# A decoder trunk on one core: attention steps with VectorE's order, POOL's share and the residual tail rearranged

## The chip, the core and the metric

The kernel runs on one NeuronCore of a Trainium2 chip, as one launch. The metric is the device time in microseconds (us) of one execution; the time of a kernel is the median of its runs. TensorE (PE) does the matmuls into eight PSUM banks, VectorE (DVE), ScalarE (ACT) and GpSimd (POOL) the work between them, and SyncE (SP) issues the loads. The engines run their own instruction streams in order and meet at semaphores, all written out by hand.

## What is computed

A trunk of two layers on one sequence of 512 tokens of width 1024, all in float32. Each layer is a half-step SwiGLU FFN, a token mixer, and another FFN. The change lies in the mixer of the even layer and in the residual add behind it. Cut to that:

```python
def dilated_pool_mixer(xn, rel_bias, w_in, q_gain, k_gain, pool_w, pool_scale, w_out):
    proj = xn @ w_in                      # 1024 -> q, k, v, u of 512 each
    q, k, v, u = jnp.split(proj, ...)
    q = rms_norm(heads(q), q_gain) * HEAD_DIM_A ** -0.5     # 8 heads of 64
    k = rms_norm(heads(k), k_gain)
    # three dilated windows with one shared bias, joined by their log-sum-exps
    attn = ...
    pooled = multi_scale_pool(u, pool_w, pool_scale)        # 4 groups of 128
    return jnp.concatenate([attn, pooled], -1) @ w_out

x = x + 0.5 * swiglu(rms_norm(x, g[0]), ...)
x = x + dilated_pool_mixer(rms_norm(x, g[1]), ...)
x = x + 0.5 * swiglu(rms_norm(x, g[2]), ...)
```

The kernel joins the three windows in one table of log counts added to the bias, so that attention is one causal softmax over 512 keys.

## The kernel before, in words

Activations lie with features on the partitions: X is 8 tiles of 128 features by 512 tokens. A weight unit is 128 x 1024 numbers: SP loads it into RAW[j], one of four slots; ScalarE copies its high part to HI[j] (L819), and VectorE subtracts it to get LO[j] (L1113, `split_unit`). A product is three matmuls of 512 columns: HI by the high part of the activations, HI by their low part, LO by the high part (L432 to L434 for whole units, L584 to L586 for half units). A unit of 8 products is 24 matmuls into one bank. `bank_free` counts the banks that VectorE has emptied, `lo_ready` the units that are split, `unit_done` the units whose matmuls are done; SP loads a slot again when its last unit is done.

**The projection** is 16 units: 0 to 7 are q and k, 8 to 11 are u (the pooling part), 12 to 15 are v (N_V is unit 12). `project(n)` on VectorE (L1177) scales a bank out. Behind unit 8 the squares of q and k are summed by head (`square_rows`, L516), ScalarE and VectorE make the reciprocal roots, and `spread(n)` (two matmuls, L528 and L529) spreads them over a bank, from which `norm_rows(n)` on VectorE (L1170) scales q and k. Here four spreads come behind unit 10, four behind unit 11, and unit 12 follows. POOL forms the windows of the pooling means (`pool_group`, L1473 to L1480).

**The attention steps** are 16, `STEPS` = four pairs of heads (hp) by four blocks of 128 queries (i). In step st TensorE does `scores(st)` (L553, two halves, banks 0 and 1), then whatever fills the time, then `turn(st - 1)` (transposes of the probabilities, L630, banks 2 and 3) and `values(st - 2)` (L646, bank 6 or 7). The fillers are half units of the v projection (`value_chunk`, steps 0 to 5, all in bank 5), transposes of v (`turn_values`, L569, bank 4), pooling matmuls (L576, bank 7), `pooled_chunk` (the output projection's pooled half, 12 matmuls, banks 5 and 4 in turn, steps 6 to 13), and from step 16 on `attended_chunk` (its attended half, eight chunks of 12 matmuls, nine of which need the first three head pairs and three the last). VectorE's chain in a step is `shifted` (L1204: adds the bias and takes the extreme), ScalarE's exponentials (L895), and `normed` (L1214 and L1219), in this order of VectorE:

```python
for st in range(NS):
    shifted(st)
    if st in (2, 4, 6): project(12 + st // 2)
    ...pool_lo of a group, pooled(m) of the last step's chunk
    if st in SPLIT_AT: split_unit(SPLIT_AT[st])
    if st in ATTN_AT: attended(ATTN_AT[st])
    normed(st)
```

`attended(hp)` splits the finished bank of a head pair: ScalarE copies its high part (L911), VectorE subtracts (L1231), one step after the last values. ScalarE runs exponentials, the HI copy, `attended`, then `turned(st - 1)` (L906: the transposed probabilities out of the bank).

**The tail.** For each of 8 tiles VectorE adds the bank to X (L1258), ScalarE scales the tile to XH (L826, `gain_tile`) and squares it (L831), VectorE makes XL (L1121, `new_x_tile`), and POOL sums the squares (L1446, L1448). After each second tile comes a split for the FFN that follows. TensorE's first FFN unit takes the tiles one by one as XL becomes ready, then comes `norm(2)` (L460: the sum over features), from which the next reciprocal root is made.

Of the kernel before, what the change touches and what calls it, by code (L numbers as in the profile page):

```python
# [30 lines left out]
P = 128  # L31
# [106 lines left out]
def trunk(nc, xT, par_d, cst_d, hot_d, relb_d, w3_d, wgr_d, poolw_d, pick_d, gu_d, down_d, down2_d, ein_d, eout_d,  # L138
          oin_d, oout_d, skew_d, out_d):
    ctx = ExitStack()  # L140
    with ctx:
# [154 lines left out]
        MIX_AT = {6 + m: m for m in range(8)}  # L296
        SPLIT_AT = {1 + 2 * n: N_POOL + n for n in range(8)}
        ATTN_AT = {4 * hp + 6: hp for hp in range(HA // 2)}
        ATTN_BANK = (0, 1, 2, 3, 5, 6, 7, 4)
# [117 lines left out]
        def _(pe):  # L417
# [86 lines left out]
            def even_mixer():  # L504
# [15 lines left out]
                def spread(n):  # L520

                    m = (4, 5, 6, 7, 0, 1, 2, 3)[n]
# [3 lines left out]
                    if n >= 4:  # L526
                        pe.wait_ge(qk_normed, n - 3)
                    pe.matmul(PS[4 + n % 4][:], PICKR[:, m * P:m * P + P], ROWH[:], start=True, stop=False)  # L528
                    pe.matmul(PS[4 + n % 4][:], PICKR[:, m * P:m * P + P], ROWL[:], start=False,  # L529
# [5 lines left out]
                unit(q0 + 2, 2, KX, xh, xl)  # L535
                for n in range(4):
                    spread(n)
                unit(q0 + 2, 3, KX, xh, xl)
                for n in range(4, 8):
                    spread(n)  # L540
                unit(q0 + 3, 0, KX, xh, xl)

                def scores(st):
                    hp, i = STEPS[st]
                    n = (i + 1) * P
                    if st == 0:
                        pe.wait_ge(qk_normed, 8)
                        pe.wait_ge(bank_free, N_V + 5)
# [7 lines left out]
                def value_chunk(m, c):  # L556

                    if c == 0:
                        pe.wait_ge(lo_ready, N_V + m + 1)
                        if m > 1:  # L560
                            pe.wait_ge(bank_free, N_V + m - 1 + 5)
                    products(m, 5, list(range(KX)), 4 * c, 4 * c + 4, xh, xl)

                def turn_values(m):
                    pe.wait_ge(bank_free, N_V + m + 5)
                    if m:
                        pe.wait_ge(v_ready, m)
                    for j in range(TT):
# [3 lines left out]
                def pool_group(g):  # L572
                    pe.wait_ge(diff_ready, g + 1)
                    if g:
                        pe.wait_ge(pool_lo, g)
                    pe.matmul(PS[7][:], POOLW[:, g, :], U[:, g, PAD:], start=True,  # L576
# [27 lines left out]
                def attended_chunk(m, k0, k1):  # L604
                    n = N_ATTN + m // 2
                    if k0 == 0:
                        pe.wait_ge(lo_ready, n + 1)
                        if m < 2:
                            pe.wait_ge(s_shift, 2 * NS - 1 + m)
                        elif m < 4:  # L610
                            pe.wait_ge(pt_ready, 2 * NS - 1 + m - 2)
                        if m == 0:
                            pe.wait_ge(attn_lo, 3)
                    if k1 == 4 and m == 0:
                        pe.wait_ge(attn_lo, 4)
                    if m == 4:
                        pe.wait_ge(half_free, 4)
                    if m == 7:
                        pe.wait_ge(bank_free, N_POOL + 3 + 5)
# [14 lines left out]
                def values(st):  # L634
                    hp, i = STEPS[st]
                    pe.wait_ge(pt_ready, 2 * st + 2)
                    if i == 0:
                        pe.wait_ge(v_ready, hp + 1)
# [977 lines left out]
```

## Time and profile before

| what | us |
|---|---|
| median of 3 runs (lowest, highest) | 2071.19 (2069.89, 2072.99) |
| the profiled execution: its time, its span | 2072.75, 2071.0 |
| PE busy in the span | 2031.7 (98%) |
| VectorE, ScalarE, POOL busy | 898.3, 726.7, 437.1 |
| mean granted clock of TensorE | 0.995 |
| the projection, attention steps and tail of the even mixer | from about 380 to 587 |

Matmuls are pipelined: one of 512 columns is shown with 0.39 us but starts 0.23 us after the one before. Idle time is told as time before an instruction, with the instruction that ended it. The attention steps run from 461 to 553 us of the span, the tail from 553 to 587.

### The profile page before, as it was taken

The page shows a single profiled execution, that of the slowest core. Times are in us where ns is not written, and L with a number is a line of the kernel's source. Part 1 is how long each engine was busy: PE and PEld are TensorE (multiplying, and loading weights), DVE is VectorE, ACT ScalarE, POOL GpSimd, SP SyncE. Part 2 cuts the span into 40 slices and gives each one's busy share as a digit, 9 for nine tenths or more (in the row PEclk, how much of TensorE's full clock was granted, in tenths as well). Part 3 has the DMA queues.
Part 4 walks back from the last instruction along what each step waited for, and adds up shares of the span by engine and source line. Part 5 has one row for each costly group of instructions (what it writes and reads, how often), then busy time and mean ns, then how long its engine had stood idle before and what let it go on. Part 6 is the DMA issues. An engine that isn't in the chain of part 4 may idle for free.

```text
span 2071.0 us, 23006 instructions
## 1 busy us (share of the span) xinstructions
PE 2031.7 (98%) x9098; PEld 1643.8 (79%) x9098; DVE 898.3 (43%) x1076; ACT 726.7 (35%) x990; POOL 437.1 (21%) x350
## 2 busy tenths in 40 slices
PE   8999999999999999999999999999998999999999
PEld 6888888866778888888888888877776788888887
DVE  6333333545543333344333334783467744333333
ACT  5323233425443232234323223554545333223231
POOL 1202112140022021122202112254034512102010
PEclk9999999999999999999999999999998999999999
DMA  4333324421123333333233333322200223333333
GB/s 174 102 92 101 93 91 136 149 72 41 62 77 97 99 94 101 93 92 117 93 101 93 100 95 91 99 83 87 75 1 1 72 92 100 94 100 94 101 93 102
DMA packets 55729, 188.89 MB, mean 91 GB/s; under 512 B 6097, under 2 KB 6353, under 8 KB 55633
## 3 DMA queue, kind: packets, MB, share of 16 engines
q1 hardware_dynamic: 55632, 187.52, 29.2%
q8 instruction: 72, 1.18, 0.2%
q14 instruction: 25, 0.20, 0.0%
HBM read 182.78 MB, written 4.72 MB: 91 GB/s over the span
## 4 chain that ended last, share of the span: by engine, by line
PE 93%; DVE 3%; ACT 1%; issue 1%; DMA 1%; POOL 1%; SPq 0%; DVEq 0%; POOLq 0%; ACTq 0%
PE PS L432 28%; PE PS L433 28%; PE PS L434 28%; PE PS L757 2%; PE PS L740 1%; DVE LO L1113 1%; DVE SQ L1327 1%; PE PS L584 1%; PE PS L553 1%; PE PS L646 0%; PE PS L586 0%; PE PS L585 0%; ACT HI L819 0%; DMA RAW<-gu_dram 0%; ACT XH L826 0%
## 5 line engine op out<-in xcount | busy, mean ns | idle before, releaser
L1113 DVE TENSOR_TENSOR LO<-RAW,HI 128x1024 fp32r<-128x1024 f32 (+1 forms) x344 | 427.2, 1242 | 1019.7 <-ACT HI L819 1019.6
L432 PE MATMUL PS<-XH,HI 128*128 128x512 f32 x1792 | 703.8, 393 | 18.4 <-DVE XL L1121 15.3
L433 PE MATMUL PS<-XL,HI 128*128 128x512 f32 x1792 | 698.9, 390 | 0.0
L434 PE MATMUL PS<-XH,LO 128*128 128x512 f32 x1792 | 698.5, 390 | 0.0
L819 ACT ACTIVATE HI<-RAW 128x1024 fp32r<-128x1024 f32 (+1 forms) x344 | 357.1, 1038 | 696.6 <-DMA RAW<-gu_dram 366.9
L432 PEld LDWEIGHTS PS<-XH,HI 128*128 128x128 f32 x1792 | 337.4, 188 | 97.4 <-DVE LO L1113 10.9
L433 PEld LDWEIGHTS PS<-XL,HI 128*128 128x128 f32 x1792 | 337.4, 188 | 70.5 <-issue 1.7
L434 PEld LDWEIGHTS PS<-XH,LO 128*128 128x128 f32 x1792 | 337.3, 188 | 70.5
L432 PE MATMUL PS<-HH,HI 128*128 128x512 f32 x704 | 273.9, 389 | 0.0
L433 PE MATMUL PS<-HL,HI 128*128 128x512 f32 x704 | 273.9, 389 | 0.0
L434 PE MATMUL PS<-HH,LO 128*128 128x512 f32 x704 | 273.9, 389 | 0.0
L1456 POOL TENSOR_TENSOR TMP<-TMP,RSTD 128x512 f32<-128x512 f32 x88 | 113.4, 1288 | 741.3 <-ACT TMP L851 741.3
L1459 POOL TENSOR_TENSOR HL<-TMP,HH 128x512 fp32r<-128x512 f32 x88 | 113.4, 1288 | 356.4 <-ACT HH L853 356.4
L434 PEld LDWEIGHTS PS<-HH,LO 128*128 128x128 f32 x704 | 132.2, 188 | 27.5
L432 PEld LDWEIGHTS PS<-HH,HI 128*128 128x128 f32 x704 | 132.2, 188 | 27.4
L433 PEld LDWEIGHTS PS<-HL,HI 128*128 128x128 f32 x704 | 132.2, 188 | 27.3
L853 ACT ACTIVATE HH<-TMP 128x512 fp32r<-128x512 f32 x88 | 55.6, 632 | 170.4 <-DVE TMP L1152 170.4
L851 ACT ACTIVATE TMP<-TMP 128x512 f32<-128x512 f32 x88 | 55.6, 632 | 167.1 <-DVE TMP L1132 167.1
L1136 DVE SCALAR_TENSOR_TENSOR X<-PS,X 128x512 f32<-128x512 f32 x112 | 76.5, 683 | 8.8 <-PE PS L434 8.8
L1132 DVE TENSOR_TENSOR TMP<-PS,RSTD 128x512 f32<-128x512 f32 x104 | 71.2, 685 | 8.4 <-PE PS L434 7.2
L1446 POOL TENSOR_TENSOR SQ<-SQ,TMP 128x512 f32<-128x512 f32 x35 | 47.1, 1345 | 110.3 <-ACT TMP L831 110.3
L1152 DVE TENSOR_TENSOR TMP<-PS,TMP 128x512 f32<-128x512 f32 x88 | 60.2, 684 | 6.0 <-PE PS L434 6.0
(188 smaller groups left out, 1480.5 us busy)
## 6 DMA issues: line engine op xcount, KB each, us to landing
RAW<-gu_dram SPq DMA_DIRECT2D x176, 512.0 KB, 3.6
RAW<-down_dram SPq DMA_DIRECT2D x64, 512.0 KB, 3.5
RAW<-oin_dram SPq DMA_DIRECT2D x32, 512.0 KB, 3.5
RAW<-down_dram SPq DMA_DIRECT2D x32, 384.0 KB, 3.0
RAW<-ein_dram SPq DMA_DIRECT2D x16, 512.0 KB, 3.5
RAW<-oout_dram SPq DMA_DIRECT2D x16, 512.0 KB, 3.5
RAW<-eout_dram SPq DMA_DIRECT2D x8, 512.0 KB, 3.6
skew_dram<-STG SPq DMA_DIRECT2D x1, 2560.0 KB, 9.7
```

The source lines that it names most:

```text
L432: pe.matmul(PS[bank][:], HI[j][:, c], hi(k), start=(n == 0), stop=False)
L433: pe.matmul(PS[bank][:], HI[j][:, c], lo(k), start=False, stop=False)
L434: last = pe.matmul(PS[bank][:], LO[j][:, c], hi(k), start=False, stop=(n == len(order) - 1))
L819: act.activation(HI[j][:, 0:kt * P], RAW[j][:, 0:kt * P], ACT.Copy).then_inc(hi_ready, 1)
L851: act.activation(SG[:, m % 2, :], GT[:, m % 2, :], ACT.Silu).then_inc(silu_ready, 1)
L853: act.activation(HH[:, m, :], HT[:, m % 2, :], ACT.Copy).then_inc(hh_ready, 1)
L1113: dve.tensor_tensor(LO[j][:, 0:kt * P], RAW[j][:, 0:kt * P], HI[j][:, 0:kt * P].bitcast(F32), ALU.subtract).then_inc(lo_ready, 1)
L1132: dve.tensor_tensor(out, PS[j][:], RSTD[:], ALU.mult).then_inc(bank_free, 1)
L1136: dve.scalar_tensor_tensor(X[:, m, :], PS[j if bank is None else bank][:], factor, X[:, m, :], ALU.mult, ALU.add).then_inc(bank_free, 1)
L1152: dve.tensor_tensor(HT[:, m % 2, :], PS[j][:], SR[:, m % 2, :], ALU.mult).then_inc(bank_free, 1)
L1456: pool.tensor_tensor(SR[:, m % 2, :], SG[:, m % 2, :], RSTD[:], ALU.mult).then_inc(sr_ready, 1)
L1459: pool.tensor_tensor(HL[:, m, :], HT[:, m % 2, :], HH[:, m, :].bitcast(F32), ALU.subtract).then_inc(hl_ready, 1)
```

## The change

Seven edits, all in the even mixer:

- **Order of the projection.** The spreads take q and k tiles in turn (SPREAD) with banks of their own (SPREAD_BANK). Unit 11 comes ahead of the first four spreads, unit 12 ahead of the other four. VectorE projects unit 11 and splits unit 15 ahead of the first norm; norms 5 to 7 follow the shift of step 0. Each step's scores wait for their own head pair's norms, and the bank users of steps 0 to 2 for the norm that read their bank.
- **VectorE's order in a step.** project(13) to project(15) and `pooled` come ahead of `shifted`.
- **attended(hp)** is moved a step earlier (steps 5, 9, 13), behind `normed` on VectorE and behind `turned` on ScalarE.
- **Weight differences on POOL.** The eight splits of the output projection (units N_POOL to N_POOL + 7) move from VectorE to POOL, behind the pooling groups. The last HI copy of them moves from step 15 to 16.
- **Fillers.** The last pooled chunk moves from step 13 to 14; attended chunks start in step 15 rather than 16.
- **Banks of the attended chunks** are 5, 4, 0, 1, 2, 3, 6, 7, with waits to match, and one closing wait on TensorE.
- **The tail** on VectorE: the add of tile m comes ahead of XL of tile m - 1; the first split there also waits for POOL's last.

The diff (lines without a change are mostly left out):

```diff
@@ -293,10 +293,13 @@
...
         POOL_AT = {1 + g: g for g in range(NG)}
-        MIX_AT = {6 + m: m for m in range(8)}
-        SPLIT_AT = {1 + 2 * n: N_POOL + n for n in range(8)}
-        ATTN_AT = {4 * hp + 6: hp for hp in range(HA // 2)}
-        ATTN_BANK = (0, 1, 2, 3, 5, 6, 7, 4)
+        MIX_AT = {(6 + m if m < 7 else 14): m for m in range(8)}
+        SPLIT_AT = {(1 + 2 * n if n < 7 else NS): N_POOL + n for n in range(8)}
+        ATTN_AT = {4 * hp + 5: hp for hp in range(HA // 2 - 1)}
+        ATTN_BANK = (5, 4, 0, 1, 2, 3, 6, 7)
...
+        SPREAD = (4, 0, 5, 1, 6, 2, 7, 3)
+        SPREAD_BANK = (4, 5, 6, 7, 5, 4, 6, 7)
@@ -519,32 +522,33 @@
...
-                    m = (4, 5, 6, 7, 0, 1, 2, 3)[n]
+                    m, bank = SPREAD[n], SPREAD_BANK[n]
                     if n == 0:
...
                     if n >= 4:
-                        pe.wait_ge(qk_normed, n - 3)
-                    pe.matmul(PS[4 + n % 4][:], PICKR[:, m * P:m * P + P], ROWH[:], start=True, stop=False)
-                    pe.matmul(PS[4 + n % 4][:], PICKR[:, m * P:m * P + P], ROWL[:], start=False,
+                        pe.wait_ge(qk_normed, max(n - 3, 2))
+                    pe.matmul(PS[bank][:], PICKR[:, m * P:m * P + P], ROWH[:], start=True, stop=False)
+                    pe.matmul(PS[bank][:], PICKR[:, m * P:m * P + P], ROWL[:], start=False,
                               stop=True).then_inc(qk_bcast, 1)
...
                 unit(q0 + 2, 2, KX, xh, xl)
+                unit(q0 + 2, 3, KX, xh, xl)
                 for n in range(4):
                     spread(n)
-                unit(q0 + 2, 3, KX, xh, xl)
+                unit(q0 + 3, 0, KX, xh, xl)
                 for n in range(4, 8):
                     spread(n)
-                unit(q0 + 3, 0, KX, xh, xl)
...
                     n = (i + 1) * P
+                    if i == 0:
+                        pe.wait_ge(qk_normed, 2 * hp + 2)
                     if st == 0:
-                        pe.wait_ge(qk_normed, 8)
                         pe.wait_ge(bank_free, N_V + 5)
@@ -557,7 +561,9 @@
...
                         pe.wait_ge(lo_ready, N_V + m + 1)
-                        if m > 1:
+                        if m == 1:
+                            pe.wait_ge(qk_normed, 5)
+                        else:
                             pe.wait_ge(bank_free, N_V + m - 1 + 5)
@@ -565,6 +571,8 @@
...
                         pe.wait_ge(v_ready, m)
+                    else:
+                        pe.wait_ge(qk_normed, 6)
                     for j in range(TT):
@@ -573,6 +581,8 @@
...
                         pe.wait_ge(pool_lo, g)
+                    else:
+                        pe.wait_ge(qk_normed, 8)
                     pe.matmul(PS[7][:], POOLW[:, g, :], U[:, g, PAD:], start=True,
@@ -605,18 +615,17 @@
...
                         pe.wait_ge(lo_ready, n + 1)
-                        if m < 2:
-                            pe.wait_ge(s_shift, 2 * NS - 1 + m)
-                        elif m < 4:
-                            pe.wait_ge(pt_ready, 2 * NS - 1 + m - 2)
                         if m == 0:
                             pe.wait_ge(attn_lo, 3)
+                            pe.wait_ge(half_free, 4)
+                        elif m == 1:
+                            pe.wait_ge(bank_free, N_POOL + 3 + 5)
+                        elif m < 4:
+                            pe.wait_ge(s_shift, 2 * NS - 1 + m - 2)
+                        elif m < 6:
+                            pe.wait_ge(pt_ready, 2 * NS - 1 + m - 4)
                     if k1 == 4 and m == 0:
                         pe.wait_ge(attn_lo, 4)
-                    if m == 4:
-                        pe.wait_ge(half_free, 4)
-                    if m == 7:
-                        pe.wait_ge(bank_free, N_POOL + 3 + 5)
                     half_product(n, m, ATTN_BANK[m], k0, k1, 0)
@@ -636,6 +645,8 @@
...
                         pe.wait_ge(v_ready, hp + 1)
+                    if st == 0:
+                        pe.wait_ge(qk_normed, 7)
                     if i == 0 and hp == 1:
@@ -657,8 +668,8 @@
...
                         pooled_chunk(MIX_AT[st])
-                    if st >= NS:
-                        attended_chunk(st - NS, 0, 3)
+                    if st >= NS - 1:
+                        attended_chunk(st - NS + 1, 0, 3)
                     if st in TURN_V:
@@ -667,12 +678,12 @@
...
                         values(st - 2)
-                for m in (2, 3):
-                    attended_chunk(m, 0, 3)
+                attended_chunk(3, 0, 3)
                 for m in range(4):
...
                     attended_chunk(m, 0, 4)
+                pe.wait_ge(bank_free, N_ATTN + 1 + 5)
@@ -915,10 +926,10 @@
...
                         split_unit(SPLIT_AT[st])
+                    if 1 <= st <= NS:
+                        turned(st - 1)
                     if st in ATTN_AT:
                         attended(ATTN_AT[st])
-                    if 1 <= st <= NS:
-                        turned(st - 1)
                     if st in TURN_V:
@@ -1165,9 +1176,10 @@
...
-                    m, gain = (4 + n, par(C_KG)) if n < 4 else (n - 4, QG[:])
+                    m = SPREAD[n]
+                    gain = QG[:] if m < 4 else par(C_KG)
                     dve.wait_ge(qk_bcast, n + 1)
-                    dve.scalar_tensor_tensor(QK[:, m, :], QK[:, m, :], gain, PS[4 + n % 4][:], ALU.mult,
+                    dve.scalar_tensor_tensor(QK[:, m, :], QK[:, m, :], gain, PS[SPREAD_BANK[n]][:], ALU.mult,
                                              ALU.mult).then_inc(qk_normed, 1)
@@ -1176,7 +1188,7 @@
...
-                for n in range(11):
+                for n in range(12):
                     project(n)
@@ -1186,11 +1198,8 @@
...
                     norm_rows(n)
-                project(11)
-                for n in range(4, 8):
-                    norm_rows(n)
-                split_unit(N_EIN + 15)
                 project(12)
+                norm_rows(4)
@@ -1233,33 +1242,38 @@
...
                 for st in range(NS):
-                    shifted(st)
                     if st in (2, 4, 6):
                         project(12 + st // 2)
+                    if st - 1 in MIX_AT:
+                        pooled(MIX_AT[st - 1])
+                    shifted(st)
+                    if st == 0:
+                        for n in range(5, 8):
+                            norm_rows(n)
                     if st - 1 in POOL_AT:
...
                                                  ALU.subtract).then_inc(pool_lo, 1)
-                    if st - 1 in MIX_AT:
-                        pooled(MIX_AT[st - 1])
-                    if st in SPLIT_AT:
-                        split_unit(SPLIT_AT[st])
+                    normed(st)
                     if st in ATTN_AT:
                         attended(ATTN_AT[st])
-                    normed(st)
                 attended(3)
-                for m in range(8):
-                    if m % 2:
-                        dve.wait_ge(unit_done, N_ATTN + m // 2 + 1)
-                    else:
-                        dve.wait_ge(half_done, 4 + m // 2 + 1)
-                    dve.tensor_tensor(X[:, m, :], PS[ATTN_BANK[m]][:], X[:, m, :],
-                                      ALU.add).then_inc(bank_free if m % 2 else half_free, 1)
-                    new_x_tile(2, m)
-                    if m % 2:
-                        split_unit(N_ATTN + m // 2 + 4)
+                for m in range(9):
+                    if m < 8:
+                        if m % 2:
+                            dve.wait_ge(unit_done, N_ATTN + m // 2 + 1)
+                        else:
+                            dve.wait_ge(half_done, 4 + m // 2 + 1)
+                        dve.tensor_tensor(X[:, m, :], PS[ATTN_BANK[m]][:], X[:, m, :],
+                                          ALU.add).then_inc(bank_free if m % 2 else half_free, 1)
+                    if m:
+                        new_x_tile(2, m - 1)
+                        if m % 2 == 0:
+                            if m == 2:
+                                dve.wait_ge(lo_ready, N_ATTN + 4)
+                            split_unit(N_ATTN + m // 2 + 3)
@@ -1463,6 +1477,11 @@
...
+            def split_unit(n):
+                j = n % SLOTS
+                pool.wait_ge(hi_ready, n + 1)
+                pool.tensor_tensor(LO[j][:], RAW[j][:], HI[j][:].bitcast(F32), ALU.subtract).then_inc(lo_ready, 1)
...
             def pool_group(g):
@@ -1523,6 +1542,10 @@
...
                 pool_group(g)
+            for n in range(N_POOL, N_POOL + 8):
+                if n == N_POOL:
+                    pool.wait_ge(lo_ready, N_POOL)
+                split_unit(n)
             for m in range(KX):
...
             ffn(1, Q_FFN[1], 3)
```

## Rows read from the trace of the kernel before

**Rows 1.** The page's first line, the length of the profiled execution.
```profile
span 2071.0 us, 23006 instructions
```

**Rows 2.** TensorE's waits, 380 to 620 us: in total, times, longest.
```profile
PE PS L432 <- DVE XL L1121: 5.1, 3, 3.4
PE PS L432 <- DVE SQB L1177: 3.1, 2, 1.8
PE PS L630 <- DVE TMP L1219: 3.0, 2, 1.6
PE PS L584 <- DVE SQB L1177: 1.8, 1, 1.8
PE PS L553 <- DVE SQB L1177: 0.9, 1, 0.9
```

**Rows 3.** Windows: stretch, its length, busy us of each engine, PEclk, DMA.
```profile
461.24:546.00 84.76, 78.34 (x468) 55.84 (x469) 46.31 (x149) 42.74 (x112) 2.23 (x3) 1.00 0.15 50
...
583.65:586.64 2.99, 2.99 (x7) 1.67 (x6) 1.05 (x2) 1.50 (x3) 0.00 (x0) 0.50 0.48 140
```

**Rows 4.** Timeline of TensorE: start, duration, line, operands, idle before.
```profile
445.01 0.39 PE L528 MATMUL PS<-ROWH,PICKR 128*128 128x512 f32 x1
...
452.26 0.45 PE L528 MATMUL PS<-ROWH,PICKR 128*128 128x512 f32 x1
...
496.20 0.92 PE L553 MATMUL PS<-QK 64*128 64x384 f32 x4
498.94 0.47 PE L584 MATMUL PS<-HH,HI 128*128 128x512 f32 x1 [1.83 <-DVE SQB L1177]
...
570.66 0.39 PE L586 MATMUL PS<-HH,LO 128*128 128x512 f32 x1
...
583.65 1.91 PE L460 MATMUL PS<-SQ,CST 128*128 128x512 f32 x2
```

**Rows 5.** Timeline of ScalarE: a HI copy and the copy of attended(3).
```profile
456.13 1.06 ACT L819 ACTIVATE HI<-RAW 128x1024 fp32r<-128x1024 f32 x1 [6.35 <-DMA RAW<-ein_dram]
...
553.22 0.60 ACT L911 ACTIVATE HH<-PS 128x512 fp32r<-128x512 f32 x1 [3.49 <-PE PS L646]
```

**Rows 6.** Timeline of VectorE: two splits, banks emptied, the tail's first add.
```profile
457.29 1.95 DVE L1113 TENSOR_TENSOR LO<-RAW,HI 128x1024 fp32r<-128x1024 f32 x1
460.40 0.69 DVE L1177 TENSOR_TENSOR SQB<-PS,RSTD 128x512 f32<-128x512 f32 x1 [1.17 <-PE PS L434]
...
498.10 0.69 DVE L1177 TENSOR_TENSOR SQB<-PS,RSTD 128x512 f32<-128x512 f32 x1
...
553.85 0.69 DVE L1231 TENSOR_TENSOR HL<-PS,HH 128x512 fp32r<-128x512 f32 x1 [5.55 <-ACT HH L911]
558.16 0.69 DVE L1258 TENSOR_TENSOR X<-PS,X 128x512 f32<-128x512 f32 x1 [3.63 <-PE PS L586]
...
576.34 1.52 DVE L1113 TENSOR_TENSOR LO<-RAW,HI 128x1024 fp32r<-128x1024 f32 x1 [0.72 <-ACT HI L819]
```

**Rows 7.** The page's groups: count, busy us, mean ns, idle before, releaser.
```profile
L1113 DVE TENSOR_TENSOR LO<-RAW,HI 128x1024 fp32r<-128x1024 f32 (+1 forms) x344 | 427.2, 1242 | 1019.7 <-ACT HI L819 1019.6
...
L1446 POOL TENSOR_TENSOR SQ<-SQ,TMP 128x512 f32<-128x512 f32 x35 | 47.1, 1345 | 110.3 <-ACT TMP L831 110.3
```

**Rows 8.** POOL's instructions of line 1473: least, median and longest ns.
```profile
L1473 POOL TENSOR_TENSOR WSUM<-WSUM x6: 1039/1040/2142, 441.7 to 458.2; 128x512 f32<-128x512 f32 x6
```

**Rows 9.** The chain in order of time: most of one pair of tiles.
```profile
577.86 0.61 DVE X L1258
...
578.49 0.73 ACT XH L826
...
579.25 0.75 DVE XL L1121
580.00 0.61 DVE X L1258
...
581.39 0.77 DVE XL L1121
```

## The prediction

> **What bounds the kernel now.** I read the page first. TensorE is busy nearly the whole span [rows 1], so only time in which TensorE stands still, or runs at its lower clock, can be won, and only in the stage that the diff touches. Second, TensorE's waits around that stage [rows 2]: 8.8 us in the attention steps (3.1 + 1.8 + 0.9 behind VectorE's emptying of a bank, L1177; 3.0 behind the probabilities, L1219) and 5.1 us in the tail behind XL, the low part of the new x tiles. Third, the windows [rows 3]: in the steps the granted clock is 1.00 although TensorE stops six times there, and VectorE is busy 46 of 85 us; behind the tail there is a stretch of 3.0 us at 0.50, that is 1.2 GHz where 2.4 GHz is full. So the pot is 8.8 + 5.1 us of waits and about half of what runs at 0.50.
>
> **Start: spreads and norms.** The four first spread pairs move behind unit 11. From the first spread pair to the fifth there are 7.25 us with 32 matmuls of one size, 0.227 us each [rows 4], so the eight of them take 1.8 us, and unit 11 ends 1.8 us earlier. Its load, and so the HI copy for the last V unit, moves as much: 456.13 [rows 5] becomes 454.3. But VectorE now subtracts that unit (1.95 us [rows 6]) ahead of the four norm_rows; queued behind this wait are norm_rows, project(12) and the fifth norm, and TensorE's spreads 5 to 8 and the first scores wait for those. Walk: HI done 455.3, split to 457.2, four norms of 0.65 us to 459.8, project(12) to 460.5; before, project(12) began at 460.40 and was done at 461.1 [rows 6]. The scores start 0.6 us earlier, less 0.2 us because value chunk (1, 0) now waits for the fifth norm. Gain 0.4 of the 0.9 us. If the DMA landed late it would be nothing or a small loss; if POOL did not slow the split (1.24 us is its mean on the page [rows 7]) 1.1. Norms 6 to 8 behind the first shift lie under that value chunk.
>
> **Steps 2 and 4.** project(13) and project(14) come ahead of the scores' shift in VectorE's order. The value chunk that fills the bank ended a step earlier, and VectorE has then finished its normed; so the bank is empty before TensorE has finished the step's scores. The two L432 waits, 3.1 us, go.
>
> **Step 6.** project(15) also moves ahead of the shift, but the step before it now ends with attended(0) on ScalarE and VectorE, and VectorE waits there for the end of values(3) on TensorE. Behind it stand project(15) and the shift of step 6; TensorE's first pooled chunk waits for project(15). Price: ScalarE starts 0.08 us after the values end and takes 0.60 (the same copy at the end, 553.22 [rows 5]), VectorE's HL takes 0.6 before the next can start [rows 6], and from the start of project(15) to the chunk there are 0.84 us (498.10 [rows 6] to 498.94 [rows 4]). That is 2.15 us, of which scores(6) cover 0.92 [rows 4]: 1.2 us stay of 1.8. Gain 0.6. The same order at steps 9 and 13 (attended 1 and 2) delays only a shift, and a chunk of 12 matmuls, 2.7 us, stands before the scores that need it. In step 13, which loses its chunk, the next shift is 2.7 us late, yet two chunks lie ahead of its turn: no wait.
>
> **Steps 14 and 15.** Before, two short steps in a row, with a HI copy and a split between the last exponentials and the probabilities. Now chunk 7 (2.7 us) is in step 14, nine matmuls (2.0 us) in each of steps 15 to 17, and VectorE has no split. Walking from step 13's start, probabilities 13, 14 and 15 are ready at 2.8, 7.5 and 11.4 us and their turns come at 5.7, 9.9 and 13.5. Both L630 waits, 3.0 us, go; the cover is 2.1 us at the tightest.
>
> Steps together: 8.8 - 0.5 (start) - 1.2 (step 6) = 7.1 us. Bounds 4.5 (another late order of 2.6 us somewhere) to 8.8.
>
> **The subtractions on POOL.** No row shows POOL at 128x1024. Its 128x512 subtraction or addition takes 1.04 us alone [rows 8] to 1.35 [rows 7], so 2.1 to 2.7 us is my bound for twice the size, and with the 2.14 that one took beside a split [rows 8], 4.3 at most. I take 2.6. Eight of them, one per two steps (over 10 us), with five steps between the HI copy and the first use: nothing on the path. They take 8 x 1.24 us [rows 7] from VectorE, which is off the path and worth nothing in itself. What a POOL operation does to VectorE beside it is the open price. The split at 457.29 took 1.95 against 1.24, and a POOL addition overlapping it 2.14 against 1.04 [rows 6 to 8]: each seems to hold the other for its length. In the steps this touches little, since the HI copy (about 1 us) lies between the exponentials and POOL's start and the probabilities take that long too; a hit would cost up to 2.6 us in a chain that has 2.1 to 6 us of cover.
>
> The Trainium skill has a rule that speaks against this move (SBUF — State Buffer, section Who interferes with whom): a VectorE operation with two SBUF inputs and a GpSimd one that reads SBUF contend for a shared port under an exclusive lock, and the later one blocks until the other is done. By that rule the tail below is dearer by the 2.0 us between its two walks; the trace's 1.95 and 2.14 us agree with it.
>
> **The tail.** Before, VectorE goes add, wait for ScalarE's XH, XL, tile by tile, and a split after each pair, 1.5 us with 0.7 of waiting for HI ahead of it [rows 6]; with 2 x (0.6 + 0.75 + 0.75) [rows 9] that is 6.4 us a pair. With the add a tile ahead, XH of one tile runs beside XL of the tile before. VectorE's own work in a pair is 2 x 0.6 + 2 x 0.75 + 1.2 = 3.9 us; ScalarE's (two gains, two squares, a HI copy) 3.7; POOL's two squares 2.7 [rows 7]. If POOL's squares and VectorE's XL and split never overlap, a pair takes 1.5 + 1.2 + 2.7 = 5.4, less a bit for adds that fit between. Which of the two holds for XL no row shows (XL never met a square before), so I walked both, from the first add at 0 (558.16 [rows 6]): first split at 5.3 (bound by its DMA), then 4.5 or 5.2 us a pair, and norm(2) on TensorE at 19.1 or 21.1. TensorE's own floor is 18.2: attended work ends at 12.7 (570.66 [rows 4]) and unit 0 takes 24 x 0.227. Before, norm(2) began at 25.5 (583.65 [rows 4]). So the tail gives 4.4 to 6.4, at most 7.3. I take 20.5, near the held end, since the split that shows holding is the nearest row: gain 5.0.
>
> The clock: the stretch at 0.50 followed stops of 1.2 and 3.4 us within 6 us. Now TensorE waits some 2 us for the seventh and eighth tile in all; stops of 1.8 us in the steps left the clock at 1.00 [rows 2, 3]. I take it that it stays up: half of 3.0 us [rows 3], 1.5.
>
> The other edits cost nothing: the bank swaps and added waits name events that lie microseconds back (chunk 0 on pooled tile 6, the closing wait on the fourth add, 5 us before TensorE asks), and the load for the last half unit, issued a step later, lands while steps 15 and 16 run.
>
> **Sum.** 7.1 + 5.0 + 1.5 = 13.6 us. The profiled span, 2071.0 [rows 1], is within 0.2 of the median of the three runs, 2071.19, so the sum goes against that: 2057.6 us. Behind the stage TensorE is full, and a saving passes on to the end.
>
> **Rivals.** (a) The tail keeps most of its length: POOL holds XL and splits in full and the stop in front of the last tiles drops the clock again. Then the tail gives 4.4 less about 2, steps 7: 2061 to 2063. For: the 1.95 us split; against: the clock at 1.00 over stops of 1.8. (b) All stops go and the tail is TensorE's: 8.8 + 7.3 + 1.5 = 17.6, 2053.6 us. Against: step 6's order is in the code. (c) The steps don't gain: the stops only change places, because VectorE waits in order for attended at the end of steps 5, 9 and 13; only the tail's 6.5 are left, 2064.7. Against: only the first of the three has a consumer close behind. (d) Slower: POOL's subtractions stand in front of the probabilities. TensorE's turn waits for a normed that is held for a whole POOL operation, eight times. It decides from the cover, 2.1 to 6 us; at 2.6 us apiece next to nothing shows, at 4.3 about 2 us each at the tight places. To end slower than before by more than 4 us, eight must expose 2.2 us each over the 13.6 won: some 2075.5 us. For: nothing but the 2.14.
>
> **How the numbers follow.** Forecast 0.63 (2055 to 2061), (a) 0.15, (b) 0.13, (c) 0.05, (d) 0.04. The range takes in (a) and (b) and leaves out (c) and (d): 2053 to 2063.5; its ends are the bounds, 8.9 and 17.6 us, with half a microsecond. About 0.2%, 4.1 us, is what a measurement of this kernel can tell from no change. Faster 0.95, within 0.01, slower 0.04.
>
> **What would show it.** TensorE's waits: no L432 or L630 row behind VectorE in the steps, one of about 1.2 us at the first L584-type matmul behind project(15), spreads 5 to 8 apart by a norm. POOL: eight 128x1024 subtractions of 2.1 to 2.7 us. Tail: first add to norm(2) 20.5 us, XL over 0.75 where a square runs. Granted clock 1.00 behind norm(2). The forecast is wrong if pairs in the tail still take 6 us, or the turn matmuls wait on L1219.

## The result, and the profile after

| | before | changed |
|---|---|---|
| median of 4 runs (lowest, highest), us | 2071.87 (2069.89, 2072.99) | 2056.60 (2053.65, 2058.72) |
| profiled execution: its time, its span, us | 2072.75, 2071.0 | 2058.72, 2056.9 |

The ratio is 0.9926, 95% interval 0.9909 to 0.9944: 15.3 us less by the medians. On another chip, with five runs of the changed kernel, it was 0.9931 (0.9917 to 0.9944), 2057.62 against 2071.58 us. The forecast was 2057.6 us.

The profiled changed run is the slowest of its four and the spans differ by 14.1 us; its first `norm` of the mixer came 1.46 us later than before's although nothing was changed ahead of it. So terms are read as lengths inside the stage, not as differences of positions. First the page's head and TensorE's waits in the same stretch as [rows 2]:

```profile
span 2056.9 us, 23014 instructions
```
```profile
PE PS L435 <- DVE XL L1132: 1.4, 1, 1.4
PE PS L594 <- DVE SQB L1189: 1.3, 1, 1.3
PE PS L463 <- POOL SQ L1460: 0.2, 1, 0.2
```

Lines are shifted by the edit: L435 was L432, L594 was L584, L463 was L460, XL's L1132 was L1121, SQB's L1189 was L1177, the tail's add L1269 was L1258, the split L1124 was L1113, POOL's L1460 was L1446. Of the 8.8 us in the steps 1.3 are left, all in step 6; of the 5.1 us in the tail 1.4 and a small wait for POOL. No turn waits for the probabilities any more.

The windows, as in [rows 3]: stretch, its length, busy us of PE, PEld, DVE, ACT and POOL, granted clock, DMA share, GB/s.

```profile
461.00:546.00 85.00, 83.61 (x505) 59.82 (x504) 42.79 (x151) 44.86 (x115) 22.38 (x12) 1.00 0.15 50
...
571.57:573.20 1.63, 1.63 (x5) 1.05 (x6) 1.03 (x1) 1.04 (x2) 0.00 (x0) 1.00 0.41 58
```

TensorE is busy 83.6 of 85 us where it was 78.3 of 84.8; POOL has 22 us there instead of 2. Behind norm(2) the clock stays at 1.00, that is 2.4 GHz, and the piece that took 2.99 us at 0.50 takes 1.63.

The tail, in VectorE's timeline (start, duration, line, operation, count):

```profile
551.35 1.37 DVE L1269 TENSOR_TENSOR X<-PS,X 128x512 f32<-128x512 f32 x2 [1.59 <-PE PS L596]
552.83 0.75 DVE L1132 SCALAR_TENSOR_TENSOR XL<-X,PAR,XH 128x512 fp32r<-128x512 f32 x1
...
558.63 1.21 DVE L1132 SCALAR_TENSOR_TENSOR XL<-X,PAR,XH 128x512 fp32r<-128x512 f32 x1
559.77 0.68 DVE L1269 TENSOR_TENSOR X<-PS,X 128x512 f32<-128x512 f32 x1
560.37 1.56 DVE L1132 SCALAR_TENSOR_TENSOR XL<-X,PAR,XH 128x512 fp32r<-128x512 f32 x1
561.85 1.21 DVE L1124 TENSOR_TENSOR LO<-RAW,HI 128x1024 fp32r<-128x1024 f32 x1
```

and in POOL's and TensorE's:

```profile
560.08 1.31 POOL L1460 TENSOR_TENSOR SQ<-SQ,TMP 128x512 f32<-128x512 f32 x1 [0.78 <-ACT TMP L842]
562.16 2.06 POOL L1460 TENSOR_TENSOR SQ<-SQ,TMP 128x512 f32<-128x512 f32 x1 [0.78 <-ACT TMP L842]
```
```profile
571.57 1.12 PE L463 MATMUL PS<-SQ,CST 128*128 128x512 f32 x2 [0.16 <-POOL SQ L1460]
```

The first add is at 551.35, norm(2) at 571.57: 20.2 us where 25.5 stood. The three waits for ScalarE in a pair are gone; only the first split and the last still wait for their HI copies, 2.05 and 0.52 us. XL takes 0.75 us alone and 1.2 to 1.6 beside a square; a square takes 1.3 alone and 2.06 beside VectorE's split (the split ends at 563.06, the square 1.16 us behind it). The pair is 5.0 us long.

| stretch | before, us | changed, us | won |
|---|---|---|---|
| first spread to first scores, with unit 11 in both | 16.23 | 9.55 + 5.44 | 1.2 |
| first scores to the tail's first add | 96.92 | 89.89 | 7.0 |
| first add to norm(2) | 25.49 | 20.22 | 5.3 |
| from there, norm and three matmuls | 2.99 | 1.63 | 1.4 |

Together 14.9 us. (Unit 11 is 24 matmuls of 0.227 us; in the changed order it lies ahead of the first spread.) Of the 7.0, 6.6 are waits; in the other 0.4 TensorE is busy, 88.5 us in that stretch against 88.9. The spans' 14.1 is that less the 1.46 us of the later start, and 0.7 more behind the stage.

### The profile page after: what moved, and what is told of

Same layout as the page of the kernel before. It is cut to its first block, busy times and chain, and to the rows that moved or that the text cites. A ratio compares the mean times of both kernels' runs of the same rounds, so it can differ in the third digit from the quotient of the medians.

```text
span 2056.9 us, 23014 instructions
## 1 busy us (share of the span) xinstructions
PE 2028.6 (99%) x9098; PEld 1642.8 (80%) x9098; DVE 893.5 (43%) x1068; ACT 726.9 (35%) x990; POOL 457.7 (22%) x358
## 4 chain that ended last, share of the span: by engine, by line
PE 94%; DVE 2%; ACT 1%; POOL 1%; DMA 1%; issue 1%; SPq 0%; DVEq 0%; POOLq 0%; ACTq 0%
PE PS L435 28%; PE PS L437 28%; PE PS L436 28%; PE PS L768 2%; PE PS L751 1%; PE PS L594 1%; DVE SQ L1341 1%; DMA RAW<-gu_dram 1%; PE PS L657 1%; PE PS L557 1%; PE PS L596 1%; PE PS L595 1%; PE PS L639 0%; DVE LO L1124 0%; POOL SQ L1460 0%
## 5 line engine op out<-in xcount | busy, mean ns | idle before, releaser
L1124 DVE TENSOR_TENSOR LO<-RAW,HI 128x1024 fp32r<-128x1024 f32 (+1 forms) x336 | 419.8, 1249 | 1009.6 <-ACT HI L830 1009.5
L435 PE MATMUL PS<-XH,HI 128*128 128x512 f32 x1792 | 702.8, 392 | 11.6 <-DVE XL L1132 11.5
L435 PEld LDWEIGHTS PS<-XH,HI 128*128 128x128 f32 x1792 | 337.1, 188 | 88.9 <-DVE LO L1124 10.8
L435 PE MATMUL PS<-HH,HI 128*128 128x512 f32 x704 | 273.9, 389 | 0.0
L435 PEld LDWEIGHTS PS<-HH,HI 128*128 128x128 f32 x704 | 132.1, 188 | 27.3
L1460 POOL TENSOR_TENSOR SQ<-SQ,TMP 128x512 f32<-128x512 f32 x35 | 48.8, 1394 | 103.1 <-ACT TMP L842 103.1
```

The source lines that it names most:

```text
L435: pe.matmul(PS[bank][:], HI[j][:, c], hi(k), start=(n == 0), stop=False)
L1124: dve.tensor_tensor(LO[j][:, 0:kt * P], RAW[j][:, 0:kt * P], HI[j][:, 0:kt * P].bitcast(F32), ALU.subtract).then_inc(lo_ready, 1)
```

## Experiments

Each kernel is before or the changed one with one thing altered. Times of kernels on different chips are compared by their ratio to before on the same chip; the lengths are those of the table above. Changed: 9.6 / 89.9 / 20.2 us (first spread to scores, scores to first add, first add to norm(2)), seen alike in two profiled runs.

**The tail alone**, in the kernel before:

```diff
-                for m in range(8):
-                    ...add(m); new_x_tile(2, m); a split after each odd m
+                for m in range(9):
+                    if m < 8: ...add(m)
+                    if m:
+                        new_x_tile(2, m - 1)
+                        if m % 2 == 0:
+                            split_unit(N_ATTN + m // 2 + 3)
```

> The kernel before with one edit, VectorE's tail of the changed kernel (each add one tile ahead of XL). Theory (the tail is worth its own term, 5.0 us from the first add to norm(2) and 1.5 us for the clock behind it): the stretch falls from 25.5 to 20 to 21 us, the granted clock behind norm(2) is 1.00, and the time is 2065.4 us (6.5 below before); the waits in the steps stay at 8.8 us. Rival (the tail gains only because the steps ahead of it became shorter or POOL took the subtractions): the stretch stays near 25 us and the time at 2070 to 2072 us.

Measured 2064.14 us against 2071.03, ratio 0.9972 (0.9962 to 0.9982); its ten runs lie between 2060.4 and 2069.2, so the lengths carry the reading. The first scores to the first add took 96.9 us as before, the first add to norm(2) 20.1. So the tail stands on its own, with its own price, and the shorter steps are no part of it. In this profile the clock fell in the steps, in a stretch where the kernel before had 1.00 with as many matmuls (windows of TensorE, this kernel's first, then before's):

```profile
540.00:550.00 10.00, 8.51 (x48) 5.74 (x49) 5.63 (x17) 6.24 (x16) 0.00 (x0) 0.83 0.01 4
```
```profile
540.00:550.00 10.00, 6.97 (x48) 4.72 (x48) 5.59 (x16) 6.19 (x16) 0.00 (x0) 1.00 0.01 3
```

One of the two waits behind the probabilities went with it (7.3 us of waits in the steps instead of 8.8), as TensorE's matmuls took 1.5 us longer there.

**The changed kernel with the old tail.** The edit is the reverse of the one above, with the wait for POOL's last split kept.

> The changed kernel with VectorE's old tail (add, XL, and a split after each pair). Theory: the stretch from the first add to norm(2) is back at 25.5 us, with TensorE stopped for some 5 us in it and about 3 us at half clock behind it, and the time is about 6.6 us above the changed kernel, 2063.2 us; the steps keep their gain of some 8 us. Rival (the two halves overlap, the steps' gain runs into the tail): the time is within 2 us of the changed kernel or of before.

Measured 2061.43 us against 2071.03, 0.9952 (0.9936 to 0.9969). Steps 89.9 us as in the changed kernel, tail 25.46. TensorE's waits and the windows around norm(2):

```profile
PE PS L435 <- DVE XL L1132: 5.1, 3, 3.4
```
```profile
568.79:576.84 8.05, 4.06 (x9) 2.43 (x10) 5.04 (x7) 4.94 (x7) 3.84 (x3) 0.72 0.00 0
576.84:579.90 3.06, 3.06 (x8) 1.80 (x7) 1.12 (x2) 1.58 (x3) 0.00 (x0) 0.62 0.53 157
```

The same 5.1 us as in [rows 2] and the lower clock behind them: the two halves of the change add up, they don't overlap.

**Scores first again** in VectorE's steps:

```diff
-                    if st in (2, 4, 6):
-                        project(12 + st // 2)
-                    if st - 1 in MIX_AT:
-                        pooled(MIX_AT[st - 1])
                     shifted(st)
+                    if st in (2, 4, 6):
+                        project(12 + st // 2)
+                    if st - 1 in MIX_AT:
+                        pooled(MIX_AT[st - 1])
```

> The changed kernel with one order undone: in each step VectorE shifts the scores first, and empties the banks (project 13 to 15, pooled) behind that. Theory: the waits of the value chunks of steps 2 and 4 come back (1.8 and 1.3 us), and that of the first pooled chunk in step 6 grows from 1.3 to some 2.4 us, since a shift now stands between attended(0) and project(15): 4.3 us more, 2060.9 us. Rival (moving norms and splits away was enough, and the order counts for nothing): the waits stay at 1.3 us in all and the time at 2056.6 us.

```profile
PE PS L435 <- DVE SQB L1189: 3.1, 2, 1.8
PE PS L594 <- DVE SQB L1189: 2.2, 1, 2.2
```

Scores to first add 94.1 us, 4.2 more than changed. The time is 2061.57 us against 2074.06, 0.9940 (0.9923 to 0.9956); its median can't tell 4 us from 2, the trace can. The order of VectorE is what ends the stops of steps 2 and 4.

**Subtractions back on VectorE.** The loop on POOL is left out, and VectorE has its split ahead of `normed`. The last of the eight stands behind step 15 here, as its HI copy does in the changed kernel; before, it was ahead of the normed of step 15:

```diff
+                    if st in SPLIT_AT:
+                        split_unit(SPLIT_AT[st])
                     normed(st)
...
+                split_unit(SPLIT_AT[NS])
                 attended(3)
```

> The changed kernel with the eight weight subtractions back on VectorE, ahead of normed as before. Theory (they lie under the fillers wherever they run): no new wait of TensorE behind the probabilities, at most 0.5 us, and the time is that of the changed kernel, 2056.6 within 1.5 us; the tightest place is step 13, with some 0.6 us of cover. Rival (the move to POOL is what ends the stops of steps 14 and 15): waits behind L1228 of 1.5 to 3 us come back and the time is 2058 to 2060 us.

```profile
PE PS L594 <- DVE SQB L1189: 1.3, 1, 1.3
PE PS L435 <- DVE SQB L1189: 1.1, 2, 0.8
```

2057.61 us against 2071.03, 0.9934 (0.9918 to 0.9951), within what the medians tell apart. No turn waits for the probabilities, as the theory had it; for step 15 that says nothing, since no split stands in its way. But the steps take 91.3 us, 1.4 more: the value chunks of steps 2 and 4 wait again, 0.4 and 0.8 us. VectorE's timeline of this kernel shows the way:

```profile
480.59 1.23 DVE L1124 TENSOR_TENSOR LO<-RAW,HI 128x1024 fp32r<-128x1024 f32 x1 [1.26 <-ACT HI L830]
...
481.92 0.88 DVE L1228 TENSOR_SCALAR TMP<-TMP,ATT 128x512 f32<-128x512 f32 x2
482.72 0.68 DVE L1189 TENSOR_TENSOR SQB<-PS,RSTD 128x512 f32<-128x512 f32 x1
```

The split of step 3 waits 1.26 us for its HI copy and takes 1.23; normed and then project(14) queue behind it, and the chunk comes 0.8 us late. Neither theory named this wait.

**Old fillers** in the changed kernel:

```diff
-        MIX_AT = {(6 + m if m < 7 else 14): m for m in range(8)}
-        SPLIT_AT = {(1 + 2 * n if n < 7 else NS): N_POOL + n for n in range(8)}
+        MIX_AT = {6 + m: m for m in range(8)}
+        SPLIT_AT = {1 + 2 * n: N_POOL + n for n in range(8)}
...
-                    if st >= NS - 1:
-                        attended_chunk(st - NS + 1, 0, 3)
+                    if st >= NS:
+                        attended_chunk(st - NS, 0, 3)
...
-                attended_chunk(3, 0, 3)
+                for m in (2, 3):
+                    attended_chunk(m, 0, 3)
```

> The changed kernel with the fillers where they were: the last pooled chunk in step 13, attended chunks from step 16, the last HI copy in step 15. Subtractions stay on POOL. Theory (the fillers in steps 14 and 15 are what ends the two stops): TensorE waits again, 0.8 us for the shift of step 14 and 1.0 us for its probabilities, 1.8 us in all (1 to 3), 2058.4 us. Rival (taking the splits off VectorE was enough): no such wait, and 2056.6 us.

```profile
PE PS L557 <- DVE ATT L1214: 0.7, 1, 0.7
PE PS L639 <- ACT TMP L918: 0.4, 2, 0.3
```
```profile
537.07 1.60 PE L557 MATMUL PS<-QK 64*128 64x512 f32 x4 [0.72 <-DVE ATT L1214]
```
```profile
535.25 0.69 DVE L1241 TENSOR_TENSOR HL<-PS,HH 128x512 fp32r<-128x512 f32 x1 [2.60 <-ACT HH L923]
```

Scores to first add 91.7 us, 1.8 more, as expected in sum. The scores of step 15 wait for the shift of step 14 (0.7; the shift is L1214 here), while the turns wait for ScalarE's copy (0.4) rather than for the probabilities; the listed waits make 1.1 of the 1.8. The second fence, TensorE's timeline, shows where some of the rest may lie: the four matmuls of those scores take 1.60 us; their second half needs the second half of the shift. The third, VectorE's, shows why that shift is late: attended(2), which the change puts at the end of step 13, keeps VectorE idle for 2.60 us, and the shift queues behind it. So this is not one of the two stops of before but the price of attended's earlier place, which the new fillers cover. The time missed the expected 2058.4: it is 2055.81 us against 2074.06, 0.9915 (0.9899 to 0.9932), no higher than the changed kernel's ratio.

**project(15) ahead of attended(0):**

```diff
-                    if st in (2, 4, 6):
+                    if st in (2, 4):
                         project(12 + st // 2)
...
                     normed(st)
+                    if st == 5:
+                        project(15)
                     if st in ATTN_AT:
                         attended(ATTN_AT[st])
```

> The changed kernel with project(15) moved on VectorE from the start of step 6 to the end of step 5, ahead of attended(0). Theory (the stop that is left in the steps, 1.3 us, is project(15) queued behind attended(0)): it goes, and the time is 1.3 us lower, 2055.3 us. Rival (the bank or the value chunk itself is late): the stop stays within 0.3 us.

The wait at the first pooled chunk is gone and the steps take 88.6 us, 1.3 less; 2053.49 us against 2074.06, 0.9902 (0.9885 to 0.9919). What holds it in the changed kernel is its order, as the timelines of VectorE and TensorE around step 6 show:

```profile
494.11 0.69 DVE L1240 TENSOR_TENSOR HL<-PS,HH 128x512 fp32r<-128x512 f32 x1 [2.63 <-ACT HH L922]
494.71 0.68 DVE L1189 TENSOR_TENSOR SQB<-PS,RSTD 128x512 f32<-128x512 f32 x1
```
```profile
495.54 0.47 PE L594 MATMUL PS<-HH,HI 128*128 128x512 f32 x1 [1.29 <-DVE SQB L1189]
```

VectorE is idle 2.63 us in front of HL, and project(15) stands behind it.

**Short squares.** POOL sums 16 columns of the squares instead of 512 in this tail:

```diff
-                    pool.tensor_tensor(SQ[:], SQ[:], GT[:, m % 2, :], ALU.add).then_inc(sq_ready, 1)
+                    n = 16 if r == 2 else T
+                    pool.tensor_tensor(SQ[:, 0:n], SQ[:, 0:n], GT[:, m % 2, 0:n], ALU.add).then_inc(sq_ready, 1)
```

> The changed kernel with POOL's sums of squares ahead of the second FFN cut to the first 16 of 512 columns (the rest of that sum is left out). Theory (in the tail POOL's squares and VectorE's XL and split hold each other up, and that sets the pace): XL is back at 0.75 us throughout where 1.2 to 1.6 stand now, a pair of tiles takes some 4.4 us rather than 5.0, and norm(2) comes 18.2 to 19.1 us behind the first add rather than 20.2; 1 to 2 us less in all. Rival (VectorE's longer XL waits for something else, ScalarE or the banks): XL keeps its 1.2 to 1.6 us and norm(2) moves by less than 0.5 us.

All 48 XL of the run, those of this tail among them, are at 0.74 to 0.75 us (least, median, longest in ns):

```profile
L1132 DVE SCALAR_TENSOR_TENSOR XL<-X,PAR,XH x48: 741/751/754, 9.4 to 1690.1; 128x512 fp32r<-128x512 f32 x48
```

and norm(2) comes 18.16 us behind the first add: TensorE's own floor, no stop left. The pair takes 4.1 us (splits at 555.94, 560.03 and 564.12). 2052.55 us against 2071.03, 0.9909 (0.9893 to 0.9926). POOL's squares and VectorE's XL and splits hold each other up; that costs the tail 2.06 us at least, since here it is TensorE that sets the end.

**Late splits,** a version to beat both: project(15) as above, the first four norms ahead of the projection's last split, and in the tail:

```diff
-                        if m % 2 == 0:
-                            if m == 2:
-                                dve.wait_ge(lo_ready, N_ATTN + 4)
-                            split_unit(N_ATTN + m // 2 + 3)
+                        if m == 4:
+                            dve.wait_ge(lo_ready, N_ATTN + 4)
+                            split_unit(N_ATTN + 4)
+                for n in range(3):
+                    split_unit(N_ATTN + 5 + n)
```

> The changed kernel with three edits on VectorE: project(15) ahead of attended(0), the first four norms ahead of the last split of the projection, and in the tail only the split that the next unit needs stays among the tiles, after the fourth add; the other three follow the last XL. Theory: the stop in step 6 goes (1.3 us), the scores start 0.3 us earlier, and norm(2) comes 18.2 to 18.7 us behind the first add, bound by TensorE itself (1.5 to 2 us less): 3.1 to 3.6 us below the changed kernel, about 2053.3 us. Rival (POOL's squares alone set the tail's pace, as each holds up an XL): norm(2) stays at 19.5 to 20.2 us and the time is 1.5 us below the changed kernel.

2052.26 us against 2074.06, 0.9893 (0.9877 to 0.9910). Lengths 9.15 / 88.4 / 19.17 us: 0.4, 1.5 and 1.05 less than changed. One wait is left, 0.7 us for XL, so the tail lies between theory and rival: without the splits among the tiles, squares still meet XL, and the one split that stayed among them took 2.32 us.

```profile
555.84 1.20 DVE L1132 SCALAR_TENSOR_TENSOR XL<-X,PAR,XH 128x512 fp32r<-128x512 f32 x1
556.96 2.32 DVE L1124 TENSOR_TENSOR LO<-RAW,HI 128x1024 fp32r<-128x1024 f32 x1
...
561.53 1.57 DVE L1132 SCALAR_TENSOR_TENSOR XL<-X,PAR,XH 128x512 fp32r<-128x512 f32 x1
```

**Both again, side by side** on one chip, five rounds.

> The changed kernel as it is, beside the version with late splits on the same chip. Theory: its stage is 15 us shorter than before's, (8.3 us to the first add of the tail, 5.3 us from there to norm(2), 1.4 us behind it), so the ratio to before is 0.9925 to 0.9935, near 2057 us. Rival (the profiled 14.1 us are all): 0.9932 to 0.994.

> The version with project(15) ahead of attended(0), the first norms ahead of the projection's last split, and three of the tail's four splits behind the last XL. Theory: the trace's three savings (1.3 us in step 6, 0.4 us at the start, 1.0 us in the tail) add up to 2.7 to 2.9 us under the changed kernel run beside it. Rival (they were a matter of the chip): no difference.

Changed 2057.62 us (0.9931, 0.9917 to 0.9944), late splits 2051.44 us (0.9898, 0.9883 to 0.9914), before 2071.58. The changed kernel's ratio lies where its theory and its rival meet, and does not choose between them. The lengths are those of the first runs within 0.15 us, 2.9 us apart in the stage. The other 3 us of the 6.2 between the medians lie far behind it: from norm(2) to the last matmul the profiled runs have 1481.7 us and 1477.8, though both kernels do the same there. Windows of the changed kernel, then of the late splits; in the odd layer's mixer these are all the stretches of 10 us with a clock below 0.99:

```profile
1540.00:1550.00 10.00, 6.77 (x30) 5.20 (x29) 6.35 (x8) 5.36 (x9) 2.04 (x2) 0.74 0.00 0
1550.00:1560.00 10.00, 10.00 (x36) 6.29 (x35) 7.84 (x9) 5.40 (x9) 3.37 (x5) 0.92 0.00 1
1570.00:1580.00 10.00, 7.40 (x35) 4.94 (x33) 8.53 (x9) 5.63 (x12) 6.20 (x4) 0.94 0.00 1
1580.00:1590.00 10.00, 9.37 (x26) 5.40 (x26) 5.93 (x5) 7.77 (x11) 3.08 (x4) 0.71 0.00 0
```
```profile
1540.00:1550.00 10.00, 8.84 (x30) 5.43 (x31) 6.39 (x8) 6.41 (x10) 2.34 (x2) 0.83 0.00 0
```

The clock falls there twice in the one and once in the other, in a stage that neither edit touches. The first profile of the late splits, the same kernel on another chip, has 1480.6 us for that stretch, 2.8 more than the 1477.8 here, and the clock falls in it a second time. So of the 6.2 us, 2.9 are shown to be the edit's, and no run shows that the rest is, though all four runs of the version lie below all five of the changed kernel.

## Why the prediction was right

**Sum.** 13.6 us were forecast; the stage gave 14.9, the medians 14.0 and 15.3 on two chips. Start and steps gave 8.3 for 7.1, the tail 5.3 for 5.0, the clock 1.4 for 1.5. That the spans come as near as 14.1 is in part luck: the changed run reached the mixer 1.46 us late. Three slips in the working changed nothing. The span of 2071.0 was set beside a median of times, while that run's time is 2072.75. The upper end of the range should be 2062.8 by the bound that it names, not 2063.5. And the window of [rows 3] holds four of the six stops, though the clock was 1.00 behind the sixth as well.

**Start.** Forecast 0.4, measured 1.2. The walk held, but the term was sized by the wrong row: I took the split at 1.95 us, held by POOL as at 457.29 [rows 6]. In the changed run it began 0.24 us ahead of POOL's operation and took 1.24, and POOL's took 1.90 instead of 1.04; at 457.29 the split had come second.

```profile
456.77 1.24 DVE L1124 TENSOR_TENSOR LO<-RAW,HI 128x1024 fp32r<-128x1024 f32 x1 [3.39 <-ACT HI L830]
```
```profile
457.01 1.90 POOL L1492 TENSOR_TENSOR WSUM<-WSUM 128x512 f32<-128x512 f32 x1
```

That is near the upper end that the text gave, 1.1, and which of the two came first was a matter of some tenths of a microsecond. The 1.2 is more than the 0.9 of waiting in [rows 2]: the wait goes whole, and spreads 5 to 8 take 2.1 us where they took 2.6. Before, they were 0.65 us apart, the length of a norm; that they would be so in the changed kernel, one of the signs forecast, did not come true (about 0.5).

**Steps 2, 4, 6.** As forecast: 3.1 us go and 1.2 of 1.8 stay (1.29). The run with the scores first brought the 3.1 back, the run with project(15) first took the 1.3 away.

**Steps 14 and 15.** Both waits went, 3.0 us, as forecast; which edit ended them is shown only in part. In the kernel before, VectorE's timeline shows what stood ahead of the probabilities (L1219) of these steps:

```profile
541.38 0.69 DVE L1231 TENSOR_TENSOR HL<-PS,HH 128x512 fp32r<-128x512 f32 x1 [0.78 <-ACT HH L911]
...
542.18 0.75 DVE L1219 TENSOR_SCALAR TMP<-TMP,ATT 128x384 f32<-128x384 f32 x2
...
546.08 1.23 DVE L1113 TENSOR_TENSOR LO<-RAW,HI 128x1024 fp32r<-128x1024 f32 x1 [1.93 <-ACT HI L819]
...
547.41 0.88 DVE L1219 TENSOR_SCALAR TMP<-TMP,ATT 128x512 f32<-128x512 f32 x2
```

In step 14 it was attended(2), in step 15 a split that waited 1.93 us for its HI copy; the prediction names the split alone. The change takes both out of the way, besides adding fillers. The run with the old fillers shows what the new ones cover: 1.8 us, behind attended(2)'s new place. The run with the splits on VectorE shows that the other splits cost no turn, but its last split is not ahead of normed. No run has the new fillers with attended(2) or that split back in its old place, so how the 3.0 us divide between order and fillers is open.

**POOL's subtractions.** 2.6 us each were taken; they take 2.37 on the mean:

```profile
L1483 POOL TENSOR_TENSOR LO<-RAW,HI 128x1024 fp32r<-128x1024 f32 x8 | 19.0, 2371 | 60.9 <-ACT HI L830 60.9
```

Rival (d) has nothing under it: the probabilities' operation kept its length (414 ns median before, 375 after), and no turn waits. One step of mine was wrong: that taking the splits off VectorE "is worth nothing in itself". It is worth 1.1 us of waits (1.4 by the length) in steps 2 and 4, since project stands behind normed and normed behind the split. I had looked for the price only where the probabilities are late.

**The tail.** 20.5 us forecast, 20.2 measured, near the held end (21.1) of the two walks. That XL is held as the split is was a choice by the nearest row. Some luck is in the 0.3: both walks were 0.9 us long (21.1 for the 20.2 of the changed run, 19.1 for the 18.2 of the short squares; pairs of 5.2 and 4.5 for 5.0 and 4.1), and 20.5 was set between them. That XL is held the short squares show, 1.2 to 1.6 us against 0.75, and the floor that TensorE sets, 18.2 forecast and 18.16 measured. The Trainium skill's rule (SBUF — State Buffer, section Who interferes with whom), that an operation of VectorE with two SBUF inputs waits for a GpSimd one that reads SBUF and the other way round, fits these rows: XL reads X and XH from SBUF and is held, while the add, which reads a bank, keeps its 0.68 us beside squares. The cost by that rule, 2.0 us between the walks, is near the 2.06 between the changed run and the short squares.

**The clock.** 1.5 forecast, 1.4 measured. It stayed up in the changed tail, in which TensorE stops for 1.45 us, and in each other profile with the new order of the tail; it fell with the old tail put back. The ground given, 1.00 over stops of 1.8 us, does not carry that far: in the steps of the tail alone it fell to 0.83 beside a stop of 1.5.

**The other rivals.** (a) was right that POOL holds XL, but needed the clock to fall in the tail, which it didn't in either profiled run of the changed kernel; (b) needed step 6 to go free and XL not to be held, which took an edit each; (c) needed new stops in the place of the old, and only the 1.3 us that were priced are there.

## What to carry to other kernels

Price an order written by hand by walking each queue: the wait that stays (1.3 us in step 6) and the one that a moved operation hides (project behind normed behind a split) are both in the order of one engine's instructions. When an add is moved ahead to hide another engine's latency, ask what the freed operations now meet: here VectorE's two-input operations met POOL's, and the gain was 5.3 us of a possible 7.3. Where medians spread by some microseconds, measure lengths between two marks in one stage.

## What was not expected

The clock fell after a shorter stop than I had held safe, and not each time. In the tail alone it was 0.83 from 540 to 550 us, around a stop of 1.47 us at 542.7; the kernel before has the same stop there, also of 1.47 us, and 1.00. So the length of a stop did not decide it. And a part of the spread between runs goes with the odd layer, behind the stage, where the prediction had taken TensorE to be full. TensorE stops there for up to 2.6 us at a time, and over the same stops the clock falls twice in the profile of the changed kernel above, once in that of the late splits beside it, and not at all in that of the old fillers; from norm(2) to the last matmul the three take 1481.7, 1477.8 and 1476.9 us. The late splits are the fastest kernel here that computes everything, at 0.9893 and 0.9898 of before.
